# Input rows of slabs 2 to 7 loaded as 32 by 32 squares and turned on VectorE, in a kernel of layer norm, attention and scan

**Profiler page.** The page is one execution under the profiler, slowest core; times in us unless marked ns, Lnnn a source line. Parts: engine busy times, 40 slices in busy tenths (PEclk is TensorE's granted clock), DMA queues, the critical chain, the costliest instruction groups (busy, mean ns, idle before and its releaser), DMA issues.

```text
span 725.9 us, 12421 instructions; the slowest of 8 cores (717.3 to 725.9 us)
## 1 busy us (share of the span) xinstructions
PE 696.6 (96%) x5095; PEld 665.4 (92%) x5095; DVE 468.4 (65%) x944; ACT 272.6 (38%) x438; POOL 32.8 (5%) x55
## 2 busy tenths in 40 slices
PE   6999999999999999998999999989999999999993
PEld 3899999999999999998888888879799999999993
DVE  5798676666666872455777877696755555554435
ACT  3555151515151515243353334533544333333320
POOL 1000000000000000020210000000000000000003
PEclk9999999999999999999999999999999999999997
DMA  7862222221214012417887746744248554545401
GB/s 213 230 201 84 84 63 83 63 75 50 77 48 122 18 43 77 103 46 198 178 144 146 153 103 124 203 190 175 72 170 262 193 179 174 174 175 177 171 1 60
DMA packets 67576, 92.64 MB, mean 128 GB/s; under 512 B 34400, under 2 KB 57208, under 8 KB 61632
## 3 DMA queue, kind: packets, MB, share of 16 engines
q1 hardware_dynamic: 65248, 84.69, 41.2%
q10 hardware_dynamic: 2272, 7.16, 3.4%
HBM read 76.72 MB, written 13.15 MB: 124 GB/s over the span
## 4 chain that ended last, share of the span: by engine, by line
PE 79%; DVE 10%; DMA 3%; ACT 2%; issue 2%; SPq 2%; POOL 0%; POOLq 0%; ACTq 0%; DVEq 0%
PE psum L862 22%; PE psum L863 21%; PE psum L864 21%; PE psum L1027 3%; PE psum L822 2%; PE psum L943 1%; DVE cv L1644 1%; PE psum L909 1%; PE psum L926 1%; SPq L587 1%; DMA s_raw<-in_w_stream 1%; PE psum L1008 1%; DVE head_inverse_sums L1755 1%; PE psum L1009 1%; DMA xb<-in_x_win 1%
## 5 line engine op out<-in xcount | busy, mean ns | idle before, releaser
L1994 DVE TENSOR_TENSOR s_lo<-s_raw,s_hi 128x2048 fp32r<-128x2048 f32 x37 | 84.8, 2292 | 73.6 <-ACT s_hi L1501 73.3
L1501 ACT ACTIVATE s_hi<-s_raw 128x2048 fp32r<-128x2048 f32 x35 | 67.0, 1914 | 112.3 <-PE psum L864 112.3
L862 PE MATMUL psum<-h_hi,s_hi 128*128 128x264 f32 x352 | 100.8, 286 | 0.0
L863 PE MATMUL psum<-h_lo,s_hi 128*128 128x264 f32 x352 | 100.7, 286 | 0.0
L864 PE MATMUL psum<-h_hi,s_lo 128*128 128x264 f32 x352 | 100.4, 285 | 0.0
L862 PE MATMUL psum<-hT_hi,wx_hi 128*128 128x256 f32 (+1 forms) x320 | 94.0, 294 | 1.7 <-DVE hT_lo L1794 1.1
L864 PE MATMUL psum<-hT_hi,wx_lo 128*128 128x256 f32 (+1 forms) x320 | 91.8, 287 | 0.0
L863 PE MATMUL psum<-hT_lo,wx_hi 128*128 128x256 f32 (+1 forms) x320 | 91.8, 287 | 0.0
L862 PE MATMUL psum<-hT_hi,wk_hi 128*128 128x256 f32 (+2 forms) x248 | 74.2, 299 | 1.0 <-DVE wk_lo L1609 1.0
L864 PE MATMUL psum<-hT_hi,wk_lo 128*128 128x256 f32 (+2 forms) x248 | 72.5, 292 | 0.0
L863 PE MATMUL psum<-hT_lo,wk_hi 128*128 128x256 f32 (+2 forms) x248 | 72.4, 292 | 0.0
(11 more groups left out here) (293 smaller groups left out, 1548.5 us busy)
## 6 DMA issues: line engine op xcount, KB each, us to landing
s_raw<-in_w_stream SPq DMA_DIRECT2D x37, 1024.0 KB, 4.9
xb<-in_x_win ACTq DMA_DIRECT2D x13, 512.0 KB, 4.0
w_raw<-in_w_ch SPq DMA_DIRECT2D x10, 512.0 KB, 4.3
kB<-k_hi_ch SPq DMA_DIRECT2D x6, 592.0 KB
kA<-k_hi_ch SPq DMA_DIRECT2D x6, 592.0 KB, 6.8
kA<-k_lo_ch SPq DMA_DIRECT2D x6, 592.0 KB, 9.3
v_heads<-v_stage SPq DMA_DIRECT2D x16, 192.0 KB, 2.3
k_hi_ch<-kst_hi SPq DMA_DIRECT2D x8, 384.0 KB, 2.7
```

The source lines that it names most:

```text
L862: pe.matmul(out, lhs[0], rhs[0], start=first, stop=False)
L863: pe.matmul(out, lhs[0], rhs[1], start=False, stop=False)
L1501: a.activation(s_hi[u % HR][:, :, :], s_raw[u % RR][:, :, :], ACT.Copy).then_inc(s_hi_done, 1)
L1994: v.tensor_tensor(s_lo[u % HR][:, :, :], s_raw[u % RR][:, :, :], raw_view(s_hi[u % HR][:, :, :]), ALU.subtract).then_inc(s_lo_done, 1)
```

**Old kernel.**

| what | value |
|---|---|
| time, median of 3 runs | 731.66 us (726.29 to 733.27) |
| the profiled execution: its own time | 727.74 us |
| its span on the slowest core (core 5) | 725.9 us (the cores: 717.3 to 725.9 us) |
| mean granted TensorE clock of the cores | 0.987 to 0.995 |
| TensorE matmul busy | 696.6 us, 96% of the span |
| VectorE busy | 468.4 us, 65% |
| ScalarE busy | 272.6 us, 38% |
| the chain that ended last | PE 79%, DVE 10%, DMA 3%, ACT 2% |
| moved by DMA | 92.64 MB in 67,576 packets, 34,400 of them under 512 B |

**Task.**

```python
def layer_norm(x, g, b):
    mu = jnp.mean(x, axis=-1, keepdims=True)
    var = jnp.mean(jnp.square(x - mu), axis=-1, keepdims=True)
    return (x - mu) * lax.rsqrt(var + LN_EPS) * g + b

def token_mixers(h, ...):
    proj = jnp.einsum('bld,de->ble', h, w_in)          # 1024 -> 2700 columns
    u, q, k, v, f_raw, z, xbc, dt_raw = jnp.split(proj, SPLIT_POINTS, axis=-1)
    # u: pooling over 2/4/8/16 rows; q, k, v, f: attention with a forget gate;
    # xbc, dt, z: causal convolution of 4 taps, silu, Mamba-2 scan
    ...
    y = jnp.einsum('ble,ed->bld', mixed, w_out)

h = layer_norm(x, ln_in_g, ln_in_b)                    # x: (2048, 1024) and (64, 1024), f32
y, state = token_mixers(h, ...)
h = layer_norm(ALPHA * h + y, ln_mix_g, ln_mix_b)
h = layer_norm(ALPHA * h + swiglu(h, w_gate, w_up, w_down), ln_ffn_g, ln_ffn_b)
```

**Change tried.** Slabs 0 and 1 and the sample rows keep their way. For slabs 2 to 7 the rows are still loaded as tiles for their moments, and mean and scale are stored to DRAM (`row_stats`). The same rows are loaded a second time, in pieces of 32 values, so that each square of 32 by 32 lies on 32 partitions (`squares_load` into `xq`, one buffer, in the place of the raw weights), with the means and scales beside them (`mr`). VectorE scales the squares by row, turns all of them with one 32 by 32 transpose instruction into `hT_raw`, and applies gain and shift by column (`cols_scaled`); ScalarE copies the high part (`cols_high`) and VectorE subtracts for the low part (`cols_low`). The eight transposes of a tile on TensorE are gone for these slabs. The sample tile, and tiles 14 and 15 for later use, still get their gain and shift in rows. The first two weight units behind the prefix ones are loaded later, as their place holds the squares. Some semaphores are merged. The diff, without the renamed counts and merged semaphores:

```diff
@@ -146,6 +146,12 @@
 
 BLOCK_SLABS = 2
 BLOCK_TILES, BLOCKS = BLOCK_SLABS * TPS, BLOCK_SLABS * KT
+NORMED = SLABS * KT
+SQ = 32
+COL_HALVES = (range(0, KT // 2), range(KT // 2, KT))
+
+
+H_COUNT = {SAMPLE_T: BLOCK_TILES + 1, TILES - 3: BLOCK_TILES + 2, TILES - 2: BLOCK_TILES + 3}
 BLOCK_BANK = ((3, 4, 5, 6, 7, 1, 2, 3), (3, 4, 5, 6, 7, 3, 4, 5))
 BLOCK_ACT = ((1, 4, 6), (0, 2, 4, 5, 6))
 BLOCK_HALVES = (range(0, 5), range(5, KT))
...
@@ -278,7 +285,9 @@
     xb = put("xb", "xb", 0, [P, 3, D])
     xr = put("xr", "xr", 0, [P, CB, 336])
     xrs = put("xrs", "xrs", 0, [P, CB, CHIST + DEC])
-    ck = [put(f"cache_k{i}", "raw", i * FOX_W * 4, [P, FOX_W]) for i in range(2)]
+    ck = [put(f"cache_k{i}", "xr", 5 * 336 * 4 + i * FOX_W * 4, [P, FOX_W]) for i in range(2)]
+    hT_raw = put("hT_raw", "hT", KT * 576 * 4, [P, KT, 576])
+    xq = put("x_squares", "raw", 0, [P, SLAB // SQ, KT, SQ])
     cv = put("cv", "cv", 0, [P, CB, MIX])
     vst = [put(f"v_stage{i}", "vst", i * FOX_W * 4, [P, FOX_W]) for i in range(2)]
     xw = put("xw", "xwbt", 0, [P, 2, SSD_W])
...
@@ -606,6 +619,24 @@
     def _(sp):
         def x_load(tile):
             sp.dma_start(xb[:, tile % 3, :], t["x_win"][tile * P:(tile + 1) * P]).then_inc(x_in[tile % 3], 16)
+
+        def squares_load(s):
+
+            x = t["x_win"][s * SLAB:(s + 1) * SLAB].rearrange("(i r) (k q j) -> q i r k j", i=SQ, q=P // SQ, j=SQ)
+            for q in range(P // SQ):
+                sp.dma_start(xq[q * SQ:(q + 1) * SQ, :, :, :], x[q]).then_inc(squares_in, 16)
+
+        def stats_round(s):
+
+            sp.wait_ge(rstd_done, TPS * s + TPS)
+            for j in range(TPS):
+                sp.dma_start(row_stats[s, j], mv[:, (TPS * s + j) % 3, :]).then_inc(stat_out, 16)
+            sp.wait_ge(stat_out, 16 * TPS * (s - BLOCK_SLABS + 1))
+            if s > BLOCK_SLABS:
+                sp.wait_ge(turned, s - BLOCK_SLABS)
+            for q in range(P // SQ):
+                sp.dma_start(mr[q * SQ:(q + 1) * SQ, :, :],
+                             row_stats[s].rearrange("t p c -> (t p) c").rearrange("(i r) c -> i r c", i=SQ)).then_inc(squares_in, 16)
 
         x_load(0)
         x_load(1)
@@ -625,13 +656,19 @@
                          (dsk, t["d_skip"].partition_broadcast(P)), (inv, t["c_inv"]), (pad, t["c_pad"]), (pscale, t["pool_scale"]),
                          (lnm, t["ln_mix"]), (pickrow, t["c_pickrow"]), (pick[0:DEC, :], t["c_pick"])):
             sp.dma_start(dst[:], src).then_inc(norm_in, 16)
+        squares_load(BLOCK_SLABS)
         sp.wait_ge(zeros_done, 1)
         sp.dma_start(lf[:, 16:18, :], t["cache_logf"]).then_inc(lf_in, 16)
         for i in range(2):
             sp.dma_start(ck[i][:, :], t["cache_k"][i * P:(i + 1) * P]).then_inc(ck_in[i], 16)
         for s in range(SLABS):
+            if 0 < s < OWN - 1:
+                stats_round(s + 2)
+                squares_load(s + 2)
             for kind, i in slab_groups(s):
                 g = GROUP[s, kind, i]
+                if (s, kind, i) == (0, "v", 1):
+                    stats_round(BLOCK_SLABS)
                 if kind == "v":
                     sp.wait_ge(evac[g % RING], g // RING + 1)
                     r, src = rows(i), vst[i % 2]
@@ -650,7 +687,8 @@
                     else:
                         for src, scr in ((raw_view(kst_hi[:, :, :]), k_hi_ch), (kst_lo[:, :, :], k_lo_ch)):
                             sp.dma_start(k_view(scr, w), src[:, :, 0:SLAB]).then_inc(k_out, 16)
-                if (s, kind, i) == (5, "v", 10):
+                if (s, kind, i) == (OWN - 1, "v", 13):
+                    sp.wait_ge(turned, SLABS - BLOCK_SLABS)
                     for u in range(2):
                         w_load(sp, PREFIX_UNITS + u)
                 elif kind == "ck":
...
@@ -816,8 +853,8 @@
         def transposes(tile):
 
             r = rows(tile)
-            pe.wait_ge(h_done, tile + 1)
-            pe.wait_ge(*((h_lo, tile - BLOCK_TILES) if tile > BLOCK_TILES else (block_lo, BLOCKS)))
+            pe.wait_ge(h_done, H_COUNT[tile])
+            pe.wait_ge(block_lo, BLOCKS)
             for b in range(KT):
                 mm = pe.transpose(rows_bank(tile)[:, b // 4, (b % 4) * P:(b % 4) * P + r], xb[0:r, tile % 3, b * P:(b + 1) * P], ident[0:r, 0:r])
             mm.then_inc(tr_full, 1)
...
@@ -948,7 +985,9 @@
         first_transposes()
         for s in range(SLABS):
             if s >= BLOCK_SLABS:
-                pe.wait_ge(h_lo, slab_tiles(s)[-1] + 1 - BLOCK_TILES)
+                pe.wait_ge(block_lo, KT * (s + 1))
+            if s == OWN:
+                pe.wait_ge(h_lo, 1)
             for pos, (kind, i) in enumerate(slab_groups(s)):
                 group(s, kind, i)
                 if s and pos == 2:
@@ -958,10 +997,6 @@
                     x_transposes(s - 1, 1)
                 if s and pos == 7:
                     prefix_state(s - 1)
-                if 0 < s < OWN and pos == 3:
-                    transposes(TPS * (s + 1))
-                if 0 < s < OWN and pos == 6:
-                    transposes(TPS * (s + 1) + 1)
                 if s == 0 and pos in (6, 7):
                     second_transposes(BLOCK_HALVES[pos - 6])
                 if s == OWN - 1 and pos == 8:
...
@@ -1255,18 +1290,23 @@
         def h_high(tile):
 
             r, c = rows(tile), col0(tile)
-            act.wait_ge(tr_full, tile + 1 - BLOCK_TILES)
-            if tile >= 4 and tile != SAMPLE_T:
-                g = slab_groups(slab_of(tile) - 2)[-1]
-                act.wait_ge(full, GROUP[(slab_of(tile) - 2,) + g] + 1)
+            act.wait_ge(tr_full, 1)
             s = slab_of(tile)
             a.activation(hT_hi[:, :, c:c + r], rows_bank(tile).rearrange("p n (b c) -> p (n b) c", c=P)[:, :, 0:r], ACT.Copy,
                          scale=real[:, s:s + 1]).then_inc(h_hi, 1)
-            next_rows(tile + 3)
+
+        def cols_high(s, blocks):
+
+            if blocks[0] == 0:
+                act.wait_ge(full, GROUP[(s - 2,) + slab_groups(s - 2)[-1]] + 1)
+            act.wait_ge(scaled, KT * (s - BLOCK_SLABS) + blocks[-1] + 1)
+            a.activation(hT_hi[:, blocks[0]:blocks[-1] + 1, cols_of(s)], hT_raw[:, blocks[0]:blocks[-1] + 1, cols_of(s)],
+                         ACT.Copy).then_inc(block_hi, len(blocks))
 
         def next_rows(nt):
 
             if nt < TILES:
+                act.wait_ge(moments, nt - 2)
                 src = t["x_sample"] if nt == SAMPLE_T else t["x_win"][nt * P:(nt + 1) * P]
                 act.dma_start(xb[0:rows(nt), nt % 3, :], src).then_inc(x_in[nt % 3], 16)
 
...
@@ -1391,12 +1431,16 @@
                     prefix_b(s - 1, 0)
                 if s and pos == 4:
                     prefix_b(s - 1, 1)
+                if 0 < s < OWN and pos in (2, 3):
+                    cols_high(s + 1, COL_HALVES[pos - 2])
                 if 0 < s < OWN and pos == 3:
-                    h_high(TPS * (s + 1))
-                if 0 < s < OWN and pos == 6:
-                    h_high(TPS * (s + 1) + 1)
+                    for nt in (TPS * s + 7, TPS * s + 8):
+                        next_rows(nt)
                 if s == OWN - 1 and pos == 8:
                     h_high(SAMPLE_T)
+                if s == 0 and pos == 9:
+                    for nt in (7, 8):
+                        next_rows(nt)
                 if s < OWN and pos == 9:
                     gates_exp(s)
                     gates_ln(s)
@@ -1580,6 +1624,8 @@
             r, k = rows(tile), tile % 3
             x = xb[0:r, k, :]
             dve.wait_ge(x_in[k], 16 * (tile // 3 + 1))
+            if tile >= BLOCK_TILES + 3:
+                dve.wait_ge(stat_out, 16 * TPS * ((tile - 3) // TPS - 1))
             moments_of(r, k, [(u, x[:, u * 512:(u + 1) * 512]) for u in range(2)]).then_inc(moments, 1)
 
         def norm_gain(tile):
...
@@ -1600,8 +1646,9 @@
             r, k = rows(tile), tile % 3
             x = xb[0:r, k, :]
             dve.wait_ge(rstd_done, tile + 1)
-            dve.wait_ge(normed, tile + 1 - BLOCK_TILES)
-            v.scalar_tensor_tensor(x, x, rstd[0:r, k:k + 1], lnb[0:r, :], ALU.mult, ALU.add).then_inc(h_done, 1)
+            dve.wait_ge(normed, H_COUNT[tile] - BLOCK_TILES)
+            scale = rstd[0:r, k:k + 1] if tile == SAMPLE_T else mv[0:r, k, 1:2]
+            v.scalar_tensor_tensor(x, x, scale, lnb[0:r, :], ALU.mult, ALU.add).then_inc(h_done, 1)
 
         def w_low(n):
             dve.wait_ge(w_hi_done, n + 1)
@@ -1610,9 +1657,32 @@
 
         def h_low(tile):
             r, c, s = rows(tile), col0(tile), slab_of(tile)
-            dve.wait_ge(h_hi, tile + 1 - BLOCK_TILES)
+            dve.wait_ge(h_hi, 1)
             v.scalar_tensor_tensor(hT_lo[:, :, c:c + r], rows_bank(tile).rearrange("p n (b c) -> p (n b) c", c=P)[:, :, 0:r], real[:, s:s + 1],
                                    raw_view(hT_hi[:, :, c:c + r]), ALU.mult, ALU.subtract).then_inc(h_lo, 1)
+
+        def cols_scaled(s):
+
+            n, c = s - BLOCK_SLABS + 1, cols_of(s)
```

(99 more changed lines are left out.)

13 lines of the change are left out of this document (5 added, 8 removed).

**Effect.** Run time went up by 3.9%.

The changed kernel is slower: ratio of the changed kernel's time to the time before 1.0393, 95% interval 1.0342 to 1.0443. It took 756.2 and 756.6 us in the runs compared; the kernel before took 724.6 to 733.3 us.

The account below looks back on a forecast made before the run. The prediction took TensorE to bound slabs 1 to 6, busy for the whole 37.0 us of a slab. Taking 10.4 us of transposes from 731.66 us, with a little lost, gave 722 us, between 716 and 744.

Parts of the forecast that it names:

- the conclusion that VectorE has room: VectorE in slabs 1 to 6: its work goes from 24.3 to about 28 us a slab, still under 36.
- The transposes hold TensorE for 0.87 us a set: TensorE, slabs 1 to 6: twelve removed sets of eight transposes, about 0.87 us each, save 10.4 us, all on the path.
- VectorE's added work: VectorE, per slab: sixteen small scalings, a 2,048-element transpose and two subtractions add some 11.7 us; dropped passes remove 7.8 us.
- the 32 by 32 transpose of 2,048 elements: VectorE, turning a slab's squares: estimated at 2.6 us from two 1,024-element passes.
- the sixteen scalings: VectorE, scaling a slab's squares: sixteen small instructions at no more than 0.41 us each.
- The small DMA pieces as the doubtful part: DMA load of each slab's squares: 8,192 pieces of 128 bytes, 30 to 50 ns each, 15 to 26 us a slab.
- a loop of 30 to 42 us: One squares buffer: load, landing, scaling and turning follow in a loop, likeliest just fitting a slab of about 35 us.
- The other side: Pieces at 50 ns or more: loop 7 us behind in five slabs, TensorE loses about 20 us; slower by over 1%: 0.29.

**Why the prediction was wrong.**

The step that failed is the conclusion that VectorE has room because its work in a slab sums to about 28 of 36 us. The main cause of the slowdown: the squares' work on VectorE was put, as one block without a break, ahead of a small instruction that TensorE needs in every slab. TensorE waited six times at its x transposes, 28.9 us in all on the slowest core (15.2 us in slab 1, then 3.8, 3.8, 2.2, 2.1 and 1.9), and each wait was followed by matmuls at a lower clock. Of the 15.2 us in slab 1, 9.4 go back to VectorE waiting for the stored statistics. With nothing changed but the order (the weighting of x ahead of the squares, the high and low halves behind the sixth and seventh groups) the kernel came to 1.0085 times the time before (1.0055 to 1.0115), from 1.0393 (1.0342 to 1.0443).

- **The transposes hold TensorE for 0.87 us a set, 10.4 us in all.** Right for a set. Dummy transposes at the old places added 1.74 us per slab of two sets where TensorE has no gap (34.48 to 36.22 us; before the change 36.19). In the reordered kernel as a whole they added 6.4 us, as slab 2 grew by only 0.8 to 0.9 us and slab 6 by nothing.
- **VectorE's added work is some 11.7 us per slab, and its sum of about 28 us fits under 36.** Right as a sum: 11.7 us by the rows, and windows of one slab's length show 28 to 29 us busy. Two terms were off and cancelled: the 32 by 32 transpose of 2,048 elements took 4.0 us where 2.6 was estimated, and the sixteen scalings 5.3 us (2.67 for eight) where 6.5 was allowed.
- **From that sum it was concluded that VectorE does not hold TensorE up.** This is where the prediction failed. An engine that is busy for 28 of 36 us can still be late. The squares' scaling, transpose and column scaling are 9.4 us that run through, behind 3.3 us of moments, at the start of the slab, and `prefix_x`, the weighting of x that TensorE's next x transposes wait for, 0.56 us long, came behind them. TensorE needs its result at the fifth group; in slab 2 it was there at 122.9 us and VectorE delivered at 126.9. The diff showed both places: `cols_scaled` ahead of the loop over groups, `prefix_x` at its third position.
- **ScalarE was left out.** It waited at the high halves for the same columns (17.1 us in slab 1, 6.2 in slab 2) with two banks behind that it had to empty. With the weighting of x (`prefix_x`) alone moved forward, TensorE's waits did not end but moved there: 17.1 us in six waits for banks on core 0, and the median span of a die's cores was 742.6 us against 747.7 and 750.6 in the changed kernel. The first move alone was not enough; the second alone was not run. The Trainium skill, PSUM — Partial Sum Buffer, section Engine vs sequencer instructions, says that the queues of ScalarE and VectorE are strictly first in, first out; the traces agree: ScalarE ran nothing in those 17.1 us, though TensorE had filled the two banks behind the high halves by 70.6 us, 13.1 us before ScalarE went on.
- **The clock was left out.** Behind a wait the granted clock is lower: 0.86 in the 12 us behind the wait of slab 2, where matmuls that start 0.18 us apart at the full clock of 2.4 GHz started 0.33 us apart; from 128 to 130 us the granted clock was 0.50, the lower level of 1.2 GHz. With dummy matmuls in place of the waits the clock stayed at 1.00 and the stretch from the first to the last x transpose fell from 259.0 to 248.9 us on core 0, though TensorE was held nearly as long (14.35 us for the wait of 14.9). So about 10 us of the loss there were clock. On that core the sum closes: 230.4 us before, less 10.4 for the transposes, plus 28.6 of waits, plus 10.1 of clock, is 258.7; measured 259.0.
- **The small DMA pieces as the doubtful part, 30 to 50 ns each, 15 to 26 us a slab, a loop of 30 to 42 us.** Wrong place, and the sizes too large. From the queue's rows, 45.7% of 754.4 us less 41.2% of 725.9 us, on 16 engines, over 52,416 more packets, is 14 ns for a piece. The load itself was near the lower end: in slab 2 the squares issued from 125.4 us were in by about 140 us, 14.6 us later, and with 6.8 us of scaling and turning that is a loop of about 21 us; they lay there for 17 us before VectorE came to them. With the same bytes in long pieces the waits of slabs 2 to 6 on core 0 were 13.7 us, as they were with the small pieces. DMA had a part in slab 1, by a term that the prediction did not have, the way of the statistics through DRAM: VectorE waited 8.4 us for their store, issued at 59.6 us behind the first squares and the stores of keys, and 1.0 us for their load. On the eight cores the two waits were 3.7 to 10.9 us, and TensorE's wait in slab 1 (9.4 to 15.4 us) was longer where they were.
- **The other side, 741 us, through a DMA loop that falls behind.** The direction came true, by another mechanism and larger: 756 us.

What stays open: why the stored statistics took so much longer to land on some cores than on others, and whether a shorter way for them would bring the reordered kernel below the kernel before. In the reordered kernel slabs 3 to 5 took 34.5 us each against 36.2 us before, but slab 1 took 41.2 to 45.6 us against 36.8, and slab 6 41.7 us against 39.2 on six of the eight cores.

**What to carry to other kernels.**

A sum of busy times tells whether an engine can keep up over a stage, not whether it is in time. Before work is moved onto an engine with room to spare, list in program order what stands behind the new block on that engine and who waits for it, and compare the block's unbroken length (here 12.7 us with the moments) with the slack of that waiter; do the same for each engine that waits for the block's result with other work queued behind. And price a gap on TensorE at more than its length: here, on a core with 28.6 us of gaps, the clock cost about 10 us more.

**What the runs showed of the hardware.**

- A 32 by 32 transpose on VectorE of 128 x 2,048 f32 took 3.85 to 4.09 us (up to 4.27 us in the reordered kernel), against 2.29 us for a subtraction of the same shape in the same trace. The Trainium skill, Vector Engine (DVE) Microarchitecture Reference, section 3.8 The reshape front-end and per-opcode configuration, describes the transpose as pipelined at one element per cycle per lane; for f32 the measurement is 1.75 times the pass that the same trace shows, and the measurement decides.
- Loads of 1 MB in 8,192 pieces of 128 bytes cost about 14 ns of one DMA engine's time per piece, where the queue's mean before, over packets of 1.3 KB, was 73 ns. Small pieces were dear per byte, cheap per piece. With the same bytes in long pieces, 48,384 packets fewer, the queue's packets took 43.8% of 751.2 us instead of 46.3% of 748.3 us on core 0: 6 ns for each piece more.
- The stores of 1 KB of statistics per tile, issued from 59.6 us, released VectorE only at 72.8 us on the slowest core, with the squares and the stores of keys issued ahead of them on the same queue; on the eight cores VectorE waited 2.2 to 9.9 us for them. With the squares in long pieces it waited 1.0 to 4.5 us for the stores, but 3.1 to 5.4 us instead of 1.0 to 2.1 us for the load back.
